# Three edits in a two-model kernel: early output units in the scan, the first sparse-attention pair in the index stage, a split sum of squares

### What is the reference?

```python
# first block, layer 0: Mamba2
z, xbc, dt = split(h @ w_in)
xbc = silu(conv(xbc)); y = ssd_chunked(xs, dt, A, B, C) + d_skip * xs   # 8 groups, 4 chunks of 128 tokens
y = rmsnorm(y * silu(z), gate_norm) @ w_out                             # 2048 -> 1024
x = x + rmsnorm(y, post_norm)
# layer 1: windowed attention, then x = x + rmsnorm(y, post_norm)
# second block, 16 meta tokens ahead of the 512
h = h + diff_attention(rms_norm(h, da_norm), ...); h = h + conv_ffn(...)
q, k, v, qi, ki, wi = split(rms_norm(h, dsa_norm) @ w_in)               # sparse attention
score = einsum('bqhk,bqh->bqk', relu(qi . ki / 8), wi)                  # 8 index heads
keep the 128 best keys of each query (16 of them the meta tokens); softmax attention over them, 16 heads
h = h + o @ w_o; h = h + conv_ffn(...); rms_norm(h, final_norm)
```

### What does the change do?

1. `Gated` and `gated_product` stand in for the general `project` at the scan's output product. The 16 weight units are put in another order: first the four units (t, 0), t = 0 to 3, that need only gated tiles 0 to 7, then the second halves. Units 0 and 1 are multiplied two tiles at a time between the last group's chunks, in place of three of four `keep_warm(4, 18)`; their last tiles and unit 2 stand behind the last chunk, in place of `keep_warm(4, 40)`. The high and low parts of gated tiles 0 to 7 are made by ScalarE and VectorE behind each chunk of the last step.
2. In the index stage the scores of a query block are issued one head at a time between tiles of a values product. GpSimd's low parts of the values weights wait until the rotations are done. The rotation of the last index tile goes to banks of its own. The products of pair 0 and ScalarE's evictions of them stand in the index stage ahead of the last values' transposes.
3. In the differential attention's norm VectorE adds six of eight squared tiles, without clearing the sum first, and TensorE sums the other two directly. The norm with 512 tokens keeps its eight on VectorE, also without the clearing.

```diff
@@ Residual
+        self.summed = KT if T == SEQ else KT - 2
     def pe_sum(self, pe):
-        pe.wait_ge(self.k.nsem["accumulated"], self.base["accumulated"] + 1 + KT)
-        self.sum_over_partitions(self.T, 6, self.k.acc)
+        k = self.k
+        for f in range(self.summed, KT):
+            pe.wait_ge(k.nsem["squared"], self.base["squared"] + f + 1)
+            for b, (c, w) in enumerate(halves(self.T)):
+                k.nc.tensor.matmul(k.ps[:, 6 + b, 0:w], k.ones, self.squares(f)[:, c:c + w], start=f == self.summed, stop=False)
+        pe.wait_ge(k.nsem["accumulated"], self.base["accumulated"] + self.summed - 1)
...
     def dve_sum(self, dve):
-        k.nc.vector.memset(k.acc[:, 0:self.T], 0.0).then_inc(n["accumulated"], 1)
-        for f in range(KT):
+        for f in range(1, self.summed):
...
@@ Gated, new
+    UNITS = [(0, 0), (1, 0), (2, 0), (3, 0), (0, 1), (1, 1), (2, 1), (3, 1)] + [(t, part) for t in range(4, KT) for part in range(2)]
...
+    def act(self, act, f):
+        k = self.k
+        k.nc.scalar.activation(self.spread.high(f), self.src(f), ACT.Copy, scale=k.col(self.gain + f)).then_inc(k.nsem["high"], 1)
+
+    def dve(self, dve, f):
+        k, s = self.k, self.spread
+        dve.wait_ge(k.nsem["high"], s.base["high"] + f + 1)
+        k.nc.vector.scalar_tensor_tensor(s.low(f), self.src(f), k.col(self.gain + f), s.high(f).bitcast(F32),
+                                         ALU.mult, ALU.subtract).then_inc(k.nsem["low"], 1)
@@ ssm, TensorE
-                            if 1 <= p <= 4 and not lin:
+                            if p == 1 and not lin:
                                 k.keep_warm(4, 18)
+                            if 2 <= p <= 4 and not lin:
+                                for u in range(2):
+                                    begun.multiply(pe, u, (2 * p - 4, 2 * p - 3), left)
...
                 step(GROUPS, lin=False)
-                k.keep_warm(4, 40)
+                for u in range(2):
+                    begun.multiply(pe, u, (6, 7), left)
+                begun.multiply(pe, 2, range(KT), left)
@@ ssm, ScalarE
                             chunk(i - 1, p - 1)
+                            if not lin:
+                                begun.act(act, 2 * p - 2), begun.act(act, 2 * p - 1)
@@ ssm, VectorE
                             chunk(i - 1, p - 1)
+                            if not lin:
+                                begun.dve(dve, 2 * p - 2), begun.dve(dve, 2 * p - 1)
...
+                    if scan and not lin:
+                        k.low_on_vector(dve, nxt, (0, 2))
                     if scan:
                         gate(i - 1)
@@ pairs
-                    step(0, att=False, tail=False)
+                    pe_first(pe, lambda: step(0, att=False, tail=False))
@@ index, GpSimd
-        k.low_all(pool, vst)
+        k.low(pool, vst, (0, 0))
+        pool.wait_ge(s_rope, 5)
+        for j in range(1, 8):
+            k.low(pool, vst, divmod(j, 4))
@@ index, TensorE
+        values(0, 0, whole)
...
+        for x in range(NH):
+            score(1, x)
+            values(0, 1, whole[x:x + 1])
+        for n in range(2, 5):
+            j = 2 * n - 3
+            if n > 2:
+                values(j - 1, 0, whole), values(j - 1, 1, whole)
+                values_transposed(j - 2)
             for x in range(NH):
+                score(n, x)
+                values(j, x // 4, whole[x % 4 * 2:x % 4 * 2 + 2])
+            values_transposed(j - 1)
+        for j in (6, 7):
+            values(j, 0, whole), values(j, 1, whole)
+            values_transposed(j - 1)
+        first_pair()
         values_transposed(7)
```

More of the change, by code:

```diff
@@ L825, in dve, with __init__, wait_unit, multiply @@
         dve.wait_ge(self.s_act, 4)
-def ssm(k, st, nxt, pre, tables):
+class Gated:
+    UNITS = [(0, 0), (1, 0), (2, 0), (3, 0), (0, 1), (1, 1), (2, 1), (3, 1)] + [(t, part) for t in range(4, KT) for part in range(2)]
+    PAIRS = [0, 1, 2, 0, 1, 2, 0, 1, 2, 0, 1, 2, 0, 2, 0, 1]
+    BANKS = [0, 1, 4, 2, 0, 1, 4, 2]
+    def __init__(self, k, st, src, gain, high, low):
+        self.k, self.st, self.src, self.gain = k, st, src, gain
+        self.spread = Spread(k, 2 * KT, None, high, low)
+        self.base, self.half = k.projected, k.halved
+        k.projected += KT
+        k.halved += KT
+    def wait_unit(self, engine, u):
+        part = self.UNITS[u][1]
+        count = sum(x[1] == part for x in self.UNITS[:u + 1])
+        if part:
+            engine.wait_ge(self.k.project_done, self.base + count)
+        else:
+            engine.wait_ge(self.k.project_half, self.half + count)
+    def act(self, act, f):
[6 more added lines that the diff above has]
+                                         ALU.mult, ALU.subtract).then_inc(k.nsem["low"], 1)
+    def multiply(self, pe, u, tiles, free):
+        k, (t, part) = self.k, self.UNITS[u]
+        xs = self.spread.parts(0, SEQ)
+        if tiles[0] == 0:
+            k.split_ready(pe, self.st, 0, u)
+            if part == 0:
+                free(u)
+        for f in tiles:
+            self.spread.ready(pe, part * KT + f)
+            m = k.product(self.st, u, k.ps[:, self.BANKS[t], :], lambda g: xs(part * KT + g), start=part == 0, stop=part == 1, tiles=[f])
+        if tiles[-1] == KT - 1:
+            m.then_inc(k.project_done if part else k.project_half, 1)
+    def before(self, u):
+        return max(x for x in range(u) if self.PAIRS[x] == self.PAIRS[u])
+    def high_after(self, act, u):
+        self.wait_unit(act, self.before(u))
+        self.k.high(act, self.st, (0, u))
@@ new lines, in gated_product, with _, free @@
+def gated_product(k, begun, nxt, norm, store, stored):
+    nc, st, n = k.nc, begun.st, k.nsem
+    units, tiles = begun.UNITS, KT
+    last = {t: u for u, (t, part) in enumerate(units) if part == 1}
+    b_sq, b_acc = k.ncount["squared"], k.ncount["accumulated"]
+    k.ncount["squared"] += tiles
+    k.ncount["accumulated"] += 1 + tiles
+    with nc.Block() as block:
+        @block.sync
+        def _(sp):
+            k.stream(sp, st, nxt)
+        @block.tensor
+        def _(pe):
+            def free(u):
+                t = units[u][0]
+                if t >= 4:
+                    pe.wait_ge(k.project_free, begun.base + t - 3)
+            norm.pe(pe)
+            for u in range(3, len(units)):
+                begun.multiply(pe, u, range(KT), free)
+            k.keep_warm(3, 16)
+        @block.scalar
+        def _(act):
+            begun.high_after(act, 4)
+            nc.scalar.preload_act_table_set("natural_log_exp_and_others")
+            for f in range(KT, 2 * KT):
+                begun.act(act, f)
+                if f == KT + 1:
+                    norm.rms(act, 0, SEQ, 6, 1)
+            begun.high_after(act, 5)
+            for u in range(4, len(units)):
+                t, part = units[u]
+                if u + 2 < len(units):
+                    begun.high_after(act, u + 2)
+                else:
+                    y = u + 2 - len(units)
+                    begun.wait_unit(act, u - 1)
+                    if y < nxt.pre:
+                        k.high(act, nxt, (0, y))
+                if part == 1:
+                    act.wait_ge(k.project_free, begun.base + t + 1)
+                    nc.scalar.activation(k.sq[:, 0:SEQ], stored(t), ACT.Square).then_inc(n["squared"], 1)
+        @block.vector
+        def _(dve):
+            k.low_on_vector(dve, st, (0, 4))
+            for f in range(KT, 2 * KT):
+                begun.dve(dve, f)
+            k.low_on_vector(dve, st, (0, 5))
+            nc.vector.memset(k.acc[:], 0.0).then_inc(n["accumulated"], 1)
+            dve.wait_ge(n["accumulated"], b_acc + 1)
+            dve.wait_ge(n["rstd_steps"], norm.base["rstd_steps"] + 2)
+            for u in range(4, len(units)):
+                t, part = units[u]
+                if u + 2 < len(units):
+                    k.low_on_vector(dve, st, (0, u + 2))
+                else:
+                    y = u + 2 - len(units)
+                    if y < nxt.pre:
+                        k.low_on_vector(dve, nxt, (0, y))
+                if part == 1:
+                    begun.wait_unit(dve, u)
+                    store(t, 0, SEQ, k.ps[:, begun.BANKS[t], :]).then_inc(k.project_free, 1)
+                    dve.wait_ge(n["squared"], b_sq + t + 1)
+                    nc.vector.tensor_tensor(k.acc[:, 0:SEQ], k.acc[:, 0:SEQ], k.sq[:, 0:SEQ], ALU.add).then_inc(n["accumulated"], 1)
+                    dve.wait_ge(n["accumulated"], b_acc + t + 2)
@@ L830, in ssm @@
+def ssm(k, st, nxt, pre, tables, begun):
     nc, ps = k.nc, k.ps
@@ L893, in _ @@
                 for c in range(CHUNKS):
+                    if c == 0:
+                        for u in range(3):
+                            sp.wait_ge(k.w_low, st.first + st.units * (st.iterations - 1) + u + 1)
+                            k.load(sp, nxt, 0, u)
                     prefix(GROUPS - 1, c)
```

(47 more changed lines are left out.)

129 lines of the change are left out of this document (83 added, 46 removed).

### What does the profiler show before the change?

One profiled execution on the slowest core, in us unless ns is written; L12 is line 12 of the kernel. 1 busy time (PEld: TensorE's weight loads), 2 busy tenths in 40 slices (PEclk: granted clock), 3 DMA queues, 4 the chain that ended last, 5 costly groups with the idle time before them and its releaser, 6 DMA issues. The chain is left out here.

```text
span 2248.6 us, 40146 instructions
## 1 busy us (share of the span) xinstructions
PE 2140.4 (95%) x14761; PEld 1871.6 (83%) x14761; DVE 1460.2 (65%) x3068; ACT 1022.7 (45%) x1893; POOL 79.3 (4%) x101
## 2 busy tenths in 40 slices
PE   6999999999999799999999999989999999999998
PEld 4777777777767688889999999977877789999886
DVE  6687877537775777776676653369467776666632
ACT  4555554435654456665443332324455554443322
POOL 1000000000000011100000000122100000000000
PEclk9999999999999999999999999988999999999999
DMA  5533331253211222222333243401111213333331
GB/s 129 137 99 104 97 93 52 75 112 66 48 38 57 66 76 66 69 82 58 90 88 93 84 113 88 99 19 38 53 38 37 75 48 95 93 93 90 106 90 50
DMA packets 354767, 174.71 MB, mean 78 GB/s; under 512 B 61055, under 2 KB 350696, under 8 KB 354664
## 3 DMA queue, kind: packets, MB, share of 16 engines
q1 hardware_dynamic: 351976, 168.19, 27.3%
q0 software_dynamic: 2688, 5.20, 1.0%
HBM read 166.58 MB, written 2.16 MB: 75 GB/s over the span
## 5 line engine op out<-in xcount | busy, mean ns | idle before, releaser
L307 PE MATMUL ps<-h_parts,parts 128*128 128x264 f32 (+3 forms) x8576 | 1307.5, 311 | 18.7 <-DVE h_parts L682 6.3
L307 PEld LDWEIGHTS ps<-h_parts,parts 128*128 128x128 f32 x8576 | 1171.3, 190 | 112.0 <-issue 19.4
L266 ACT ACTIVATE parts<-ring 128x1024 fp32r<-128x1024 f32 (+1 forms) x284 | 309.3, 1092 | 648.0 <-PE ps L307 457.0
L282 DVE TENSOR_TENSOR parts<-ring,parts 128x1024 fp32r<-128x1024 f32 (+1 forms) x268 | 339.2, 1268 | 166.0 <-ACT parts L266 165.1
L307 PE MATMUL ps<-wide_parts,parts 128*128 128x512 f32 (+1 forms) x720 | 245.6, 341 | 0.0
L307 PE MATMUL ps<-up_hidden,parts 128*128 128x264 f32 (+1 forms) x1056 | 241.4, 322 | 1.8 <-PEq L2791 1.8
L307 PEld LDWEIGHTS ps<-up_hidden,parts 128*128 128x128 f32 x1056 | 175.1, 188 | 17.4 <-issue 2.1
L2774 DVE TENSOR_TENSOR up_u<-ps,norm_rstd 128x264 f32<-128x264 f32 (+2 forms) x176 | 74.8, 426 | 160.5 <-PE ps L307 153.1
L307 PEld LDWEIGHTS ps<-wide_parts,parts 128*128 128x128 f32 x720 | 136.1, 189 | 16.1
L307 PE MATMUL ps<-gated_high,parts 128*128 128x512 f32 x256 | 82.2, 401 | 3.9 <-DVE wide_parts L1249 3.2
L3104 DVE TENSOR_TENSOR res<-ps,res 128x264 f32<-128x264 f32 (+2 forms) x72 | 31.4, 455 | 83.2 <-PE ps L307 69.3
(11 more groups left out here) (327 smaller groups left out, 2518.9 us busy)
## 6 DMA issues: line engine op xcount, KB each, us to landing
ring<-in_ffn_w_up SPq DMA_DIRECT2D x88, 512.0 KB, 3.8
ring<-in_ssm_w_in SPq DMA_DIRECT2D x48, 512.0 KB, 4.0
ring<-in_ffn_w_down SPq DMA_DIRECT2D x32, 704.0 KB, 4.6
ring<-in_da_w_qkv SPq DMA_DIRECT2D x24, 512.0 KB, 4.0
ring<-in_dsa_w_in SPq DMA_DIRECT2D x24, 512.0 KB, 3.7
ring<-in_att_w_in SPq DMA_DIRECT2D x40, 256.0 KB, 3.7
ssm_prefix<-prefix_rows SPq DMA_DIRECT2D x32, 256.0 KB, 4.1
ring<-in_ssm_w_out SPq DMA_DIRECT2D x16, 512.0 KB, 3.7
```

What stands on the lines that cost most here:

```text
L266: self.nc.scalar.activation(self.part(st, u, 0), self.slot(x, st.kt), ACT.Copy).then_inc(self.w_high, 1)
L282: self.nc.vector.tensor_tensor(self.part(st, u, 1), self.slot(u % st.ring, st.kt), self.part(st, u, 0).bitcast(F32), ALU.subtract).then_in ...
L307: m = self.nc.tensor.matmul(out, w[:, n], b, start=start and f == j == 0, stop=stop and f == st.kt - 1 and j == 2)
```

### How long did it take before?

| | before |
|---|---|
| median of the timed runs | 2241.99 us |
| the profiled execution | 2250.37 us, span 2248.6 us |
| TensorE busy (share of the span) | 2140.4 us (95%) |
| VectorE busy | 1460.2 us (65%) |
| ScalarE busy | 1022.7 us (45%) |
| GpSimd busy | 79.3 us (4%) |
| mean granted TensorE clock | 0.981 |
| moved by DMA | 174.71 MB, mean 78 GB/s |

### What did the forecast say?

The prediction took TensorE, busy for 95% of the span, as the bound, counting its filler, idle time and clock. It summed scan 12 + index 16 + norm 4 = 32 us, so 2210 us, range 2197 to 2226.

### What happened to the run time?

Faster: a run takes 1.0% less time than it did.

The changed kernel took 2219.78 us (median of four runs, 2216.56 to 2220.36) against 2241.62 us of before: a ratio of 0.9898 with a 95% interval of 0.9881 to 0.9915, so 22.9 us (19.1 to 26.7) of 2241.62. The time is inside the range of the prediction, and 9.8 us above its likeliest value.

A forecast was written before the change was run, and what follows sets the result against it.

The forecast's parts named there:

- The scan term: Product behind the scan: 17 us of moved weight units, less 7.5 us VectorE stretch, plus 2.9 us start-up wait; 12 us net.
- The norm term: Differential norm: fewer VectorE additions and no clearing take 3.5 us of TensorE's 4.2 us wait; 0.5 us at the other norm.
- The index term: Index stage: VectorE's idle time behind its selection goes and rotations run without GpSimd, less a TensorE wait; 16 us net.
- the early pair: End of the index stage: with pair 0 ready, VectorE goes straight to the rotation instead of sitting idle for 14.5 us.
- the 18 us that the forecast counted as lost to the clock: Index stage: 7.5 and 10.5 us lost at clocks 0.50 and 0.79, since scores paced by ScalarE ran alone.
- 14.5 and 3 us gained and 8 us lost: Index stage: VectorE's idle 14.5 us and some 3 us from rotations gained, some 8 us of TensorE waiting lost; netted as 16.
- The forecast let it keep its length: Index stage: VectorE's selection, already nearly continuous (46.90 of 50 us), doesn't get shorter; the gain is what follows it.
- the forecast that TensorE would wait 8 us for VectorE: Before pair 0's scores: TensorE waits some 8 us for VectorE and comes out of it at half clock.
- The 3 us expected from rotations without GpSimd beside them: Index stage: some 3 us more gained because rotations run without GpSimd beside them.
- Between tiles of values products the scores run at full clock: Index stage: scores that ran alone, paced by ScalarE, should run at full clock; 7.5 and 10.5 us had been lost.

### Why was the prediction right and wrong?

The forecast was 2210 us, 32 us faster; measured were 2219.78 us, 22.9 us faster. Its range held the time. Two of its three terms came out near what was forecast, the third was too large and its reason was wrong.

**What caused the measured outcome.** Mostly TensorE's filler and idle time behind the scan: with the scan's edits alone the kernel was 12.1 us faster (ratio 0.9946), and the trace shows 126.7 us become 113.4 us between the scan's last input product and the end of its output product. Next comes the index stage: with the index edits alone the kernel was 9.7 us faster (0.9957), while the stage's mean granted clock rose from between 0.81 and 0.85 to 0.98 and TensorE's idle time there fell from about 14 to 3.8 us. What the clock is worth is seen best with the scores of a query block kept together, as before: the same matmuls then keep TensorE busy for 93.6 us in place of 101.2 to 106.5, and idle for 9.2 us in place of about 14. No run isolates the clock. The rest is the norm, 3.7 us by the traces.

**The scan term (12 us forecast, 12.1 measured, from 7.9 to 16.4).** The step said that three weight units of 5.8 us each move into filler and idle time, and that VectorE's two low parts, each behind ScalarE's high part, stretch a chunk by 2 us. The trace shows the three periods between the last group's four chunks 5.7 us longer together (19.6 us in place of 13.8), where 6 us were forecast, and VectorE waiting 1.83 us for the high part in each. The units moved are worth 17 us; 13.3 us were left in the trace. Here the mechanism was right, not only the number.

**The norm term (4 us forecast, 3.7 in the traces).** The step said that three additions and a clearing fewer take most of TensorE's wait of 4.22 us for VectorE's sum, and that the norm with 512 tokens gives 0.5 us. The wait went to nothing, and 1.9 us of it were filled by the squares that TensorE sums itself. But the sum ends 5.2 us earlier, and 2.4 us of that come from an order that the step didn't count: VectorE now makes a weight unit's low part behind the sum. At the other norm no gain can be seen. This part wasn't run alone, so that the total came out is in part luck.

**The index term (16 us forecast, 9.7 measured) is the step that failed.** It said that the gain is what follows VectorE's selection of keys, since VectorE stood idle for 14.5 us until the products of the sparse attention's first pair (pair 0) were evicted, and that the early pair removes that. Two runs answer it. With the first pair's products alone put back behind the last values' transposes, the kernel took 2219.82 us, no more than with it. With the pair early and three of GpSimd's low parts held back, so that the selection was 8.5 us shorter, VectorE went straight to the rotation, then waited 7.2 us for TensorE, and the kernel took 2218.82 us. What ended the stage was TensorE's queue, in the changed kernel and also before, as VectorE's idle time behind the selection says. So the 18 us that the forecast counted as lost to the clock (15 us at 0.50 and 50 us at 0.79), and then left out as hidden behind the selection, stood in the queue that ended the stage, and the gain came out of that queue: less half clock and fewer waits. The 14.5 us were a symptom of that queue: in a second profile of the same kernel the wait was 7.1 us. A state that varies between executions (a stage of 119.9 us in one and 115.4 us in another) can't be priced from one of them. The term's parts as written, 14.5 and 3 us gained and 8 us lost, also add up to 9.5 us and not to 16; that 9.5 is near the 9.7 measured is luck, as none of the three came out.

**VectorE's selection got longer.** The forecast let it keep its length; it went from 84.7 to 96.1 us, mostly because GpSimd's low parts moved into VectorE's weighted sums (21.5 us in place of 13.0). It cost nearly nothing, as TensorE's queue ended the stage: with the low parts held back, the sums took 13.0 us again and the kernel 2218.82 us. So the forecast that TensorE would wait 8 us for VectorE failed too; the wait before pair 0's first score was 1.54 us. The 3 us expected from rotations without GpSimd beside them were smaller: one rotation's sum went from 2.33 to 0.71 us, another stayed at 2.7 us.

**"Between tiles of values products the scores run at full clock" was right, and bought nothing.** The clock was 0.98. But with the scores of a block together again, the stage was 4.2 us shorter at a clock of 0.95 (2215.39 us, ratio 0.9872 against 0.9898, with intervals that overlap), since two neighbouring scores run side by side on the two halves of the array (1.13 us for two, 1.12 us for one between products). What the clock needed was less: a values product between whole blocks of scores. From that kernel, putting the first two blocks of scores together and the later ones as early as before took the clock from 0.95 to 0.90 and made TensorE busy for 3.7 us more; putting back the rotation's wait for VectorE left the clock at 0.95 and made TensorE idle for 3.0 us more. The kernel before has both, one right behind the other, and a clock of 0.81 to 0.85; that their meeting makes the rest of the loss is argued, not shown.

### What carries over to other kernels?

Before pricing a wait, ask whether its far end is an engine that was itself slowed: a wait that changes between two profiles of one kernel is a symptom, and the gain lies at its cause. Idle time of one engine at the end of a stage says that another engine ends it, so what that other engine loses in the stage counts in full. Here a stretch of small, paced matmuls cost the clock of what followed; breaking it up by whole blocks was enough, and finer interleaving can cost more than it returns where neighbours would have run side by side. When work is moved ahead on one engine, look at which instructions its helpers now land beside; here it was harmless only because another engine ended the stage.

### What did the runs show of the hardware?

- VectorE's operations with two tensors from SBUF stood still while GpSimd made a low part; its maxima and replacements didn't. A weighted sum of 128x512 took 752 ns on average in the kernel before and 1358 ns in the changed one, one of them 2973 ns, with a GpSimd operation of 2.65 us inside the group. MAX8 (695 ns) and MATCH_REPLACE8 (676 ns) on 512 keys took the same in both kernels. An operation with a single tensor input can be held too: a TENSOR_SCALAR of 128x128 that started at 1478.54 beside a GpSimd operation (1477.66 to 1480.02) took 1.56 us in place of 0.29. The Trainium skill, page "SBUF — State Buffer", section "SBUF: two separate sides", describes the pair of ports that VectorE and GpSimd share as an exclusive lock, which a VectorE operation takes if it runs in a two-port performance mode, or if it has two SBUF inputs while the GpSimd operation reads SBUF; the one that comes second waits for the whole instruction of the other. The traces agree for the weighted sums: 2973 - 752 = 2.2 us of extra length beside an instruction of 2.65 us. In which mode the TENSOR_SCALAR ran no trace shows.
- Two float32 products of 64x128 by 64x512 on opposite 64 rows of the array, issued one after the other, took 1.13 us together, and one between full products took 1.12 us.
- The granted clock of one and the same stage differs from execution to execution: 0.81 in one profile of the kernel before and 0.85 in another.
